# Reordering the attention entry of a two-layer encoder: key slabs, query slabs, scores and two norm sums

## The chip, the cores and the metric

The kernel runs on all eight cores of one Trainium2 chip. Every core computes 64 of the 512 output frames, with no exchange between cores, so all eight run the same program on their own frames. The metric is the device time in microseconds of the slowest core. One execution was also profiled, and the profile shows its slowest core, core 4.

## The reference

```python
def rmsnorm(x, w):
    y = xf * lax.rsqrt(jnp.mean(xf * xf, axis=-1, keepdims=True) + EPS)
    return y * w
# layer 0: mamba2 mixer, then conv-FFN, each "sandwiched" by a norm ahead and one behind
h = h + rmsnorm(mamba2_mixer(rmsnorm(h, a_norm_pre), ...), a_norm_post)
h = h + rmsnorm(conv_ffn(rmsnorm(h, f_norm_pre[0]), ...), f_norm_post[0])
# shared keys and values, once
kv = rmsnorm(h, kv_norm) @ w_kv + b_kv            # 1024 -> 2 * 256
# layer 1: queries, sliding-window attention with sinks, then conv-FFN
q = rmsnorm(h, b_norm_pre) @ w_q + b_q            # 1024 -> 1024, 16 heads of 64
s = q k^T / 8, masked; p = softmax([s, sink])[..., :-1]
h = h + rmsnorm((p @ v) @ w_o + b_o, b_norm_post)
h = h + rmsnorm(conv_ffn(rmsnorm(h, f_norm_pre[1]), ...), f_norm_post[1])
```

All is float32, with 1024 channels.

## The kernel before

Channels lie on partitions, frames along the free dimension. The 1024 channels of the stream `h` are eight tiles of 128 (`KT` = 8). Weights come as slabs of 128x1024 (512 KB), in a fixed order, into a ring of 22 places; SP issues each load when the place's former slab has been used (`slab_used`, which PE counts up at the end of a slab). Each engine runs its own program written out by hand, in order, and the programs meet at semaphores. A float32 matmul shows as two records.

Two places are touched by the change.

**Behind the mixer (boundary 0).** PE ends the output projection (`tail_rows`, L424). Tile by tile ACT squares the result (`mix_squares`, L895, counts up `bsq_done`), and DVE adds the eight squares into `post_sums` (L1316, seven additions, `post_added`). PE then sums over partitions by a matmul with a matrix of ones (`post_squares`, L461), ACT makes the inverse root (`rsqrt`, L715 and L716), DVE scales and adds to the stream (`boundary`, L1301 and L1307) and ACT writes the first tile of the next input (`next_parts`, L921), with which PE starts the FFN's first slabs (L471). In between, PE runs `keep_clock(WARM[1])`: ten matmuls of ones with ones (L286) whose result nobody reads, "keepers" below.

**Ahead of the attention (boundary 1).** The queries are computed early, from parts of the input that need no norm: six query slabs (`query_slab`, L511) run while ACT and DVE finish the norm behind the FFN, and POOL adds squares. Then PE runs the two key slabs side by side (`first_slabs` with `kv`, L502; step by step as the tiles `hk` come from ACT), then `pre_squares(1, NV)` (L466), the sum from which ACT makes `rpre`. Then come query slab 6, `scores(0)` and `scores(1)` (L536), query slab 7, the two value slabs (L502), `scores(2)`, `v_tokens` (L544 and L545) and the rest of the attention. DVE needs `rpre` for everything that follows: `queries(0)` (L1396 to L1402, queries 0 to 3, gives `qz_done` 1 and 2), `kv_scale` (L1384), `masked_max` (L1409 to L1416), `queries(1)` (slabs 4 to 7, waits for slab 7), `normalise` (L1420 to L1423). ACT adds the bias of keys and values (`kv_bias`, L970, `kv_done`) and takes the exponentials (`exp_scores`, L980). `scores(0)` needs `qz_done` 1 and `kv_done` 1; `scores(1)` needs `qz_done` 2 and `kv_scaled` 2; `v_tokens` needs `kv_done` 4 and `masked` 2.

Of the kernel before, what the change touches and what calls it, by code (L numbers as in the profile page):

```python
# [15 lines left out]
KT = DM // P  # L16
# [34 lines left out]
KS0 = KV0 + Q_FIRST  # L51
# [6 lines left out]
SUM_STEP = 8  # L58
FIRST_BANKS = (2, 0, 1, 7, 4, 5)

WARM = (9, 10, 4, 8, 2, 10)
LATE = 4
SUMS_AT = (256, 0)
SCORE_BANKS = ((7, 0), (1, 4), (7, 0), (1, 4))
# [121 lines left out]
def pool_program(k, pool):  # L186
    pool.memset(k.ones[:, :], 1.0).then_inc(k.ones_set, 1)
    pool.wait_ge(k.ones_set, 1)
    pool.affine_select(out=k.ident[:, :], in_=k.ones[:, :], compare_op=ALU.is_equal, fill=0.0,
                       base=0, pattern=[[1, P]], channel_multiplier=-1).then_inc(k.consts_ready, 1)  # L190
    pool.affine_select(out=k.tri[:, :], in_=k.ones[:, :], compare_op=ALU.is_ge, fill=0.0,
                       base=0, pattern=[[1, P]], channel_multiplier=-1).then_inc(k.consts_ready, 1)

    def add_squares(t, width):
        for c in range(1, KT):
            pool.wait_ge(k.bsq_done, 16 * t + KT + c + 1)
            if c > 1:
                pool.wait_ge(k.bsq_added, t * (KT - 1) + c - 1)
            before = k.stream_sums[:, 0:width] if c > 1 else k.sqs[:, 0, 0:width]
            pool.tensor_tensor(k.stream_sums[:, 0:width], before, k.sqs[:, c, 0:width], ALU.add).then_inc(k.bsq_added, 1)  # L200

    pool.wait_ge(k.slab_used, U0)
    pool.memset(k.o2[:, :, NQ:P], 0.0).then_inc(k.padded, 1)
    pool.memset(k.hs1[:, :, NQ:P], 0.0).then_inc(k.padded, 1)
    add_squares(0, NU)
    for m in range(1, KT):
        pool.wait_ge(k.bsq_done, 16 + m + 1)
        if m > 1:
            pool.wait_ge(k.post_added, KT - 1 + m - 1)
        before = k.post_sums[:, 0:NV] if m > 1 else k.sqs[:, 0, 0:NV]  # L210
        pool.tensor_tensor(k.post_sums[:, 0:NV], before, k.sqs[:, m, 0:NV], ALU.add).then_inc(k.post_added, 1)
    add_squares(1, NV)
# [12 lines left out]
def pe_program(k, pe):  # L225
    ps = k.ps
# [36 lines left out]
    def first_slabs(jobs, parts_done, base, also=None, skew=0, lead=0):  # L263

        for step in range(KT + lead + skew * (len(jobs) - 1)):
            if step < KT:
                pe.wait_ge(parts_done, base + step + 1)
            if also:
                also(step)
            for j, (n, bank, block) in enumerate(jobs):  # L270
                c = step - lead - skew * j
                if not 0 <= c < KT:
                    continue
                if c == 0:
                    slab_ready(n)
                last = block(n, c, bank)
                if c == KT - 1:
                    last.then_inc(k.slab_used, 1)
# [178 lines left out]

    def post_squares(t, width):

        pe.wait_ge(k.post_added, (t + 1) * (KT - 1))  # L460
        pe.matmul(ps[:, 0, SUMS_AT[t]:SUMS_AT[t] + width], k.ones[:, :], k.post_sums[:, 0:width], start=True, stop=True).then_inc(k.sq_summed, 1)  # L461

    def pre_squares(t, width):

        pe.wait_ge(k.bsq_added, t * (KT - 1) + KT - 1)
        pe.matmul(ps[:, 7, 0:width], k.ones[:, :], k.stream_sums[:, 0:width], start=True, stop=True).then_inc(k.sq_summed, 1)  # L466
# [18 lines left out]
    for kk in range(FT - 2):  # L485
        pe.wait_ge(k.f_lo_done, kk + 1)
        pe.wait_ge(k.dlo_done, kk + 1)
        for m in range(KT) if kk else (6, 7, *last_up):
            if kk == 0 and m in last_up[::2]:
                pe.wait_ge(k.u_done, FT - 2 + last_up.index(m) // 2)  # L490
            last = down_block(kk, m, kk == 0, False)
# [3 lines left out]
    for m in range(KT):  # L495
        last = down_block(FT - 2, m, False, False)
# [5 lines left out]
    kv = lambda n, c, bank: pe.matmul(ps[:, bank, 0:NV], weights(n, c), k.hk[:, c, :], start=(c == 0), stop=(c == KT - 1))  # L502

    def query_slab(t):

        n = KV0 + t if t < Q_FIRST else KV0 + t + 2
        slab_ready(n)
        for c in range(KT):
            if t == 0:
                pe.wait_ge(k.q_part_done, c + 1)  # L510
            last = pe.matmul(ps[:, QUERY_BANKS[t // 4] + t % 4 // 2, t % 2 * 2 * NQ:(t % 2 + 1) * 2 * NQ], weights(n, c), k.apart[:, c, :],  # L511
                             start=(c == 0), stop=(c == KT - 1))
        last.then_inc(k.slab_used, 1)
# [4 lines left out]
    post_squares(1, NV)  # L518
    for t in range(1, Q_FIRST):
        query_slab(t)  # L520
    first_slabs([(KS0, 0, kv), (KS0 + 1, 1, kv)], k.part_done, KT, None, 1)
    pre_squares(1, NV)

    def scores(u):

        kt, h = u // 2, u % 2
        pe.wait_ge(k.qz_done, u + 1)
        pe.wait_ge(k.kv_done, kt + 1)
        if u == 1:
            pe.wait_ge(k.kv_scaled, 2)  # L530
        if u >= 2:
            pe.wait_ge(k.masked, u - 1)
        if u == 3:
            pe.wait_ge(k.vtok_done, 1)
        for t in range(4):
            last = pe.matmul(ps[0:NQ, SCORE_BANKS[u][t // 2], (t % 2) * NV:(t % 2 + 1) * NV], k.qz[:, kt * 4 + t, h, :], k.kp[:, kt, :],  # L536
                             start=True, stop=True)
        last.then_inc(k.scores_ready, 1)
# [56 lines left out]
                last.then_inc(k.half_ready, 1)  # L595

    query_slab(6)
    scores(0)
    scores(1)
    query_slab(7)  # L600
    pe.wait_ge(k.qz_done, 2)
    for i in range(2):
        slab(VS0 + i, 2 + i, kv)
    scores(2)
# [50 lines left out]
    for ct in range(1, CT1):  # L655
        if ct >= 3:
            pe.wait_ge(k.u1_done, ct - 2)
        for i in range(4):
            n = U1 + 4 * ct + i
            slab_ready(n)  # L660
            for c in range(KT):
                last = pe.matmul(ps[:, ct % 3, i * P:(i + 1) * P], weights(n, c), k.hs1[:, c, :], start=(c == 0), stop=(c == KT - 1))  # L662
# [25 lines left out]
    for ct in range(2):  # L688
        for p in range((FT - LATE) // 2, FT // 2):
            if ct == 0:  # L690
                pair_ready(p)
            last = down_pair(p, ct)
# [366 lines left out]
def dve_program(k, dve):  # L1059
    ps = k.ps  # L1060
# [247 lines left out]
            if c + 1 < KT:  # L1308
                scaled(c + 1)

    for m in range(1, KT):
        dve.wait_ge(k.bsq_done, m + 1)
        if m > 1:
            dve.wait_ge(k.post_added, m - 1)
        before = k.post_sums[:, 0:NU] if m > 1 else k.sqs[:, 0, 0:NU]
        dve.tensor_tensor(k.post_sums[:, 0:NU], before, k.sqs[:, m, 0:NU], ALU.add).then_inc(k.post_added, 1)  # L1316
# [61 lines left out]
    def kv_scale(i):  # L1378
        if i < 2:
            dve.wait_ge(k.slab_used, KS0 + i + 1)  # L1380
        else:
            dve.wait_ge(k.slab_used, VS0 + i - 1)
            dve.wait_ge(k.kv_done, i - 1)
        dve.tensor_tensor(k.kvs[i % 2][:, :], ps[:, (0, 1, 2, 3)[i], 0:NV], k.rpre[:, 0:NV], ALU.mult).then_inc(k.kv_scaled, 1)  # L1384


    def queries(kt):
        dve.wait_ge(k.slab_used, KV0 + (4, KT + 2)[kt])
        if kt:
            dve.wait_ge(k.qz_done, 2)  # L1390
        bank = QUERY_BANKS[kt]
        src = ps[:, bank:bank + 2, 0:4 * NQ].rearrange("p b (i q) -> p b i q", i=2)

        for dst, at, r in ((k.qs, 0, k.rpre[:, NV - NQ:NV]), (k.qs2, NQ, k.rqboth[:, :])):
            for j in range(2):
                own.done(dve.tensor_tensor(dst[:, 2 * j:2 * j + 2, :], src[:, j, :, at:at + NQ], mid(r, 2), ALU.mult))  # L1396
        own.wait()
        own.link(dve.tensor_tensor(k.qs[:, :, :], k.qs[:, :, :], k.qs2[:, :, :], ALU.add))
        b = k.par[:, COL["b_q"] + 4 * kt:COL["b_q"] + 4 * kt + 4].rearrange("p (i o) -> p i o", o=1)
        for h in range(2):  # L1400
            r = slice(64 * h, 64 * h + 64)
            dve.tensor_tensor(k.qz[r, 4 * kt:4 * kt + 4, h, :], k.qs[r, :, :], b[r, :, :].to_broadcast([64, 4, NQ]), ALU.add).then_inc(k.qz_done, 1)  # L1402


    def masked_max(u):
        dve.wait_ge(k.scores_ready, u + 1)
        kt, h = u // 2, u % 2
        for i, bank in enumerate(SCORE_BANKS[u]):
            own.done(dve.tensor_tensor(k.probs[u][:, 2 * i:2 * i + 2, :], ps[0:NQ, bank, 0:2 * NV].rearrange("p (i t) -> p i t", i=2),  # L1409
                                       mid(k.amask[:, :], 2), ALU.add))  # L1410
        own.wait()
        dve.tensor_reduce(out=k.rmax[u][:, :], in_=k.probs[u][:, :, :], axis=AX_X, op=ALU.max).then_inc(k.masked, 1)
        dve.wait_ge(k.masked, u + 1)
        sink = k.nsink[:, kt * 8 + h * 4:kt * 8 + h * 4 + 4]
        own.link(dve.scalar_tensor_tensor(out=k.nmax[u][:, :], in0=k.rmax[u][:, :], scalar=-(CH ** -0.5), in1=sink, op0=ALU.mult, op1=ALU.min))
        dve.tensor_tensor(k.dsink[u][:, :], k.nmax[u][:, :], sink, ALU.subtract).then_inc(k.nmax_done, 1)  # L1416
# [17 lines left out]

    dve.wait_ge(k.qz_zeroed, 1)
    own.link(dve.tensor_tensor(k.rqboth[:, :], k.rpost[:, NV - NQ:NV], k.rpre[:, NV - NQ:NV], ALU.mult))
    queries(0)
    kv_scale(0)
    kv_scale(1)
    masked_max(0)  # L1440
    masked_max(1)
    queries(1)
    normalise(0)
    kv_scale(2)
    normalise(1)
    kv_scale(3)
    masked_max(2)
    masked_max(3)
    normalise(2)
# [335 lines left out]
```

## Time and profile before

| | |
|---|---|
| time, median of 3 runs | 647.13 us (646.67 to 647.55) |
| profiled execution: time, span of its slowest core | 647.05 us, 645.3 us |
| spans of cores 0 to 7 | 642.6, 643.2, 643.5, 642.2, 645.3, 644.3, 643.7, 643.1 us |
| `scores(0)` and `scores(1)` on PE, cores 0 to 7 | 2.79, 2.79, 2.79, 2.79, 4.26, 4.46, 4.46, 4.40 us |
| PE busy | 625.2 us, 97% of the span |
| DVE, ACT, POOL busy | 362.5, 279.9, 13.9 us |
| memory read | 120.43 MB |

PE is busy nearly all the time, so what counts is where PE stands still or runs slowly. The two score groups are the same work on every core; their length differs because the granted clock does. The time of the execution is 1.75 us more than the span of its slowest core.

### The profile page before, as it was taken

The numbers are of one execution on the slowest core, as the hardware profiler recorded it, in microseconds if no ns is written. First come the engines' busy times: TensorE is split into PE (matmuls) and PEld (weight loads), VectorE is DVE, ScalarE is ACT, GpSimd is POOL, SyncE is SP. The second block draws the span as 40 slices with busy tenths as digits, with TensorE's granted clock in tenths as the row PEclk, the third lists the DMA queues.
The fourth block names the chain that finished last, engine by engine and source line by source line (L and its number), as shares of the span: only waits on it lengthen the run. The fifth ranks groups of instructions, "written<-read, shape, count | busy, mean of one in ns | idle before, by whom it ended". The sixth has DMA issues, their size and how long they took to land.

```text
span 645.3 us, 10282 instructions; the slowest of 8 cores (642.2 to 645.3 us)
## 1 busy us (share of the span) xinstructions
PE 625.2 (97%) x3999; PEld 570.6 (88%) x3999; DVE 362.5 (56%) x820; ACT 279.9 (43%) x606; POOL 13.9 (2%) x30
## 2 busy tenths in 40 slices
PE   6999999999999999999999999999998999999995
PEld 5798889898888989899999999999997789999951
DVE  3778876869696866401554544575573833423322
ACT  4558656564747364301633222455462431322321
POOL 0000000000000000000200000000031000000000
PEclk9999999999999999999999999999999999999998
DMA  8835625152524333485376666667779919999940
GB/s 234 287 97 168 162 87 183 59 196 54 175 85 145 103 126 102 161 289 193 117 265 200 197 201 200 202 214 227 230 214 320 316 45 290 317 291 301 297 157 17
DMA packets 38090, 121.41 MB, mean 188 GB/s; under 512 B 4536, under 2 KB 9050, under 8 KB 38042
## 3 DMA queue, kind: packets, MB, share of 16 engines
q1 hardware_dynamic: 33674, 116.49, 55.6%
q10 hardware_dynamic: 4368, 4.26, 2.5%
q8 instruction: 32, 0.52, 0.4%
q14 instruction: 16, 0.13, 0.1%
HBM read 120.43 MB, written 0.31 MB: 187 GB/s over the span
## 4 chain that ended last, share of the span: by engine, by line
PE 87%; DVE 7%; ACT 2%; issue 1%; DMA 1%; SPq 0%; POOL 0%; DVEq 0%; POOLq 0%
PE ps L471 18%; PE ps L662 11%; PE ps L243 9%; PE ps L235 6%; PE ps L236 6%; PE ps L237 6%; PE ps L482 5%; PE ps L415 4%; PE ps L668 3%; PE ps L590 2%; PE ps L483 2%; PE ps L511 1%; PE ps L339 1%; PE ps L321 1%; PE ps L639 1%
## 5 line engine op out<-in xcount | busy, mean ns | idle before, releaser
L235 PE MATMUL ps<-hs,whi 128*128 128x512 f32 x192 | 78.3, 408 | 0.0
L471 PE MATMUL ps<-hs,raw 128*128 128x194 f32 x464 | 77.6, 327 | 0.1
L471 PEld LDWEIGHTS ps<-hs,raw 128*128 128x128 f32 x464 | 76.3, 189 | 0.7 <-ACT hs L921 0.6
L236 PE MATMUL ps<-hs,whi 128*128 128x512 f32 x192 | 75.4, 393 | 0.0
L237 PE MATMUL ps<-hs,wlo 128*128 128x512 f32 x192 | 75.4, 392 | 0.0
L1114 DVE SCALAR_TENSOR_TENSOR cacc<-xbc,par,cacc 128x511 f32<-128x511 f32 (+3 forms) x96 | 63.9, 666 | 6.2 <-ACT cacc L776 3.9
L243 PE MATMUL ps<-hw,raw 128*128 128x194 f32 (+1 forms) x384 | 65.8, 328 | 0.0
L243 PEld LDWEIGHTS ps<-hw,raw 128*128 128x128 f32 x384 | 64.0, 189 | 0.6
L482 PE MATMUL ps<-f,dhi 128*128 128x384 f32 x176 | 50.4, 360 | 0.2 <-DVE dlo L1333 0.2
L947 ACT ACTIVATE cv<-u,par 128x192 f32<-128x192 f32 x44 | 21.7, 540 | 53.3 <-DVE u L1339 53.3
L483 PE MATMUL ps<-f,dlo 128*128 128x192 f32 x176 | 44.1, 250 | 0.0
L235 PEld LDWEIGHTS ps<-hs,whi 128*128 128x128 f32 x192 | 36.3, 189 | 8.0 <-issue 0.5
L237 PEld LDWEIGHTS ps<-hs,wlo 128*128 128x128 f32 x192 | 36.3, 189 | 7.9
L236 PEld LDWEIGHTS ps<-hs,whi 128*128 128x128 f32 x192 | 36.4, 189 | 7.4 <-issue 0.2
L471 PE MATMUL ps<-hs,more 128*128 128x194 f32 x240 | 40.0, 327 | 0.0
L471 PEld LDWEIGHTS ps<-hs,more 128*128 128x128 f32 x240 | 39.6, 189 | 0.0
L1350 DVE SCALAR_TENSOR_TENSOR cv<-u,par,cv 128x192 f32<-128x192 f32 x88 | 31.8, 415 | 9.2 <-ACT cv L947 9.2
L220 DVE TENSOR_TENSOR wlo<-raw,whi 128x1024 fp32r<-128x1024 f32 x24 | 29.3, 1220 | 12.9 <-ACT whi L710 12.9
L776 ACT ACTIVATE cacc<-xbc,par 128x512 f32<-128x512 f32 (+1 forms) x32 | 23.8, 745 | 28.8 <-DVE xbc L1103 15.4
L483 PEld LDWEIGHTS ps<-f,dlo 128*128 128x128 f32 x176 | 33.6, 191 | 0.0
L482 PEld LDWEIGHTS ps<-f,dhi 128*128 128x128 f32 x176 | 33.0, 188 | 0.4 <-issue 0.4
L1339 DVE TENSOR_TENSOR u<-ps,rpre 128x388 f32<-128x388 f32 x22 | 12.3, 560 | 35.9 <-PE ps L471 30.2
(252 smaller groups left out, 1041.7 us busy)
## 6 DMA issues: line engine op xcount, KB each, us to landing
raw<-in_slabs SPq DMA_DIRECT2D x132, 512.0 KB, 5.5
more<-in_slabs SPq DMA_DIRECT2D x50, 512.0 KB, 4.9
further<-in_slabs SPq DMA_DIRECT2D x34, 512.0 KB, 6.9
csb<-cs_scratch ACTq DMA_DIRECT2D x8, 514.0 KB, 4.3
h<-in_x SPq DMA_DIRECT2D x8, 256.0 KB, 9.0
par<-in_par SPq DMA_DIRECT2D x1, 306.0 KB, 10.1
rows<-in_rows SPq DMA_DIRECT2D x1, 256.0 KB
out<-down SPq DMA_DIRECT2D x2, 128.0 KB, 2.3
```

What stands on the lines that cost most here:

```text
L220: eng.tensor_tensor(k.wlo[i % HALVES][:, :], k.raw[PLACES[n][0]], k.whi[i % HALVES][:, :], ALU.subtract).then_inc(k.lo_ready(n)[0], 1)
L235: pe.matmul(ps[:, bank, :], wh, k.hs[:, c, 0, :], start=(c == 0), stop=False)
L236: pe.matmul(ps[:, bank, :], wh, k.hs[:, c, 1, :], start=False, stop=False)
L237: return pe.matmul(ps[:, bank, :], wl, k.hs[:, c, 0, :], start=False, stop=(c == KT - 1))
L243: return pe.matmul(ps[:, bank, 0:src.shape[1]], weights(n, c), src, start=(c == 0), stop=(c == KT - 1))
L415: last = pe.matmul(ps[:, m, 0:width], weights(n, m), src, start=False, stop=False)
L471: up = lambda n, c, bank: pe.matmul(ps[:, bank, 0:NU], weights(n, c), k.hs0[:, c, :], start=(c == 0), stop=(c == KT - 1))
L482: pe.matmul(ps[:, m, 0:2 * NV], wh, k.f0[:, kk, :, :].rearrange("p s t -> p (s t)"), start=start, stop=False)
L483: return pe.matmul(ps[:, m, 0:NV], wl, k.f0[:, kk, 0, :], start=False, stop=stop)
L662: last = pe.matmul(ps[:, ct % 3, i * P:(i + 1) * P], weights(n, c), k.hs1[:, c, :], start=(c == 0), stop=(c == KT - 1))
L1114: ins = dve.scalar_tensor_tensor(out=dst, in0=src, scalar=col(k, "a_conv", (3 - s) * 32 + tile), in1=dst, op0=ALU.mult, op1=ALU.add)
L1350: ins = dve.scalar_tensor_tensor(out=k.cv[q][:, v, :], in0=k.u[q][:, v, 2 - s:NU - s], scalar=w, in1=k.cv[q][:, v, :], op0=ALU.mult, op1=A ...
```

## The change

The norm's sum `pre_squares(1, NV)` moves from behind the second key slab to between the two; these are no longer run side by side, and the first waits for all eight tiles of its input. Query slab 7 moves ahead of the scores. On DVE the first key scale goes ahead of `queries(0)`, and `queries(1)` ahead of the first `masked_max`; the value scales move up with it by one place each. At boundary 0 DVE adds only seven of the eight squares (six additions), and PE sums the last square by a second matmul into the same bank. `WARM[1]`, the keepers at boundary 0, goes from 10 to 6. The order of the weight slabs is unchanged.

```diff
-WARM = (9, 10, 4, 8, 2, 10)
+WARM = (9, 6, 4, 8, 2, 10)
...
-            pool.wait_ge(k.post_added, KT - 1 + m - 1)
+            pool.wait_ge(k.post_added, KT - 2 + m - 1)
...
-        pe.wait_ge(k.post_added, (t + 1) * (KT - 1))
-        pe.matmul(ps[:, 0, SUMS_AT[t]:SUMS_AT[t] + width], k.ones[:, :], k.post_sums[:, 0:width], start=True, stop=True).then_inc(k.sq_summed, 1)
+        pe.wait_ge(k.post_added, KT - 2 + t * (KT - 1))
+        last = pe.matmul(ps[:, 0, SUMS_AT[t]:SUMS_AT[t] + width], k.ones[:, :], k.post_sums[:, 0:width], start=True, stop=(t == 1))
+        if t == 0:
+            pe.wait_ge(k.bsq_done, KT)
+            last = pe.matmul(ps[:, 0, SUMS_AT[t]:SUMS_AT[t] + width], k.ones[:, :], k.sqs[:, KT - 1, 0:width], start=False, stop=True)
+        last.then_inc(k.sq_summed, 1)
...
-    first_slabs([(KS0, 0, kv), (KS0 + 1, 1, kv)], k.part_done, KT, None, 1)
+    pe.wait_ge(k.part_done, 2 * KT)
+    slab(KS0, 0, kv)
     pre_squares(1, NV)
+    slab(KS0 + 1, 1, kv)
...
     query_slab(6)
+    query_slab(7)
     scores(0)
     scores(1)
-    query_slab(7)
-    pe.wait_ge(k.qz_done, 2)
...
-    for m in range(1, KT):
+    for m in range(1, KT - 1):
         dve.wait_ge(k.bsq_done, m + 1)
...
+    kv_scale(0)
     queries(0)
-    kv_scale(0)
     kv_scale(1)
+    queries(1)
     masked_max(0)
     masked_max(1)
-    queries(1)
+    kv_scale(2)
     normalise(0)
-    kv_scale(2)
+    kv_scale(3)
     normalise(1)
-    kv_scale(3)
     masked_max(2)
```

## Rows read from the trace of the kernel before

**Rows 1.** The page's head.
```profile
span 645.3 us, 10282 instructions; the slowest of 8 cores (642.2 to 645.3 us)
```
**Rows 2.** Core 4 by stretch: busy time of PE, PEld, DVE, ACT, POOL; clock; DMA.
```profile
476.00:478.00 2.00, 1.76 (x15) 1.45 (x13) 1.79 (x6) 1.31 (x4) 1.57 (x4) 1.00 0.11 18
498.00:500.00 2.00, 1.85 (x6) 1.46 (x7) 0.00 (x0) 0.35 (x2) 0.00 (x0) 0.50 1.03 307
510.00:512.00 2.00, 1.01 (x8) 0.64 (x7) 2.00 (x4) 0.48 (x2) 0.00 (x0) 1.00 1.06 342
540.00:560.00 20.00, 20.00 (x181) 20.00 (x180) 8.04 (x31) 6.19 (x15) 0.00 (x0) 1.00 0.96 308
```
**Rows 3.** Timeline of PE, core 4, from the key slabs on (start, length).
```profile
488.00 5.36 PE L502 MATMUL ps<-hk,more 128*128 128x192 f32 x32
493.20 0.49 PE L466 MATMUL ps<-sq,ones 128*128 128x192 f32 x2
493.52 1.96 PE L511 MATMUL ps<-apart,more 128*128 128x132 f32 x16
498.15 4.26 PE L536 MATMUL ps<-kp,qz 128*66 128x192 f32 x16 [2.66 <-ACT kp L970]
502.25 1.96 PE L511 MATMUL ps<-apart,raw 128*128 128x132 f32 x16
504.05 5.36 PE L502 MATMUL ps<-hk,raw 128*128 128x192 f32 x32
511.71 0.30 PE L544 MATMUL ps<-ident,vp 128*128 128x128 f32 x1 [0.99 <-ACT vp L970]
514.58 0.66 PE L573 MATMUL ps<-pta,vtok 128*64 128x264 f32 x2
```
**Rows 4.** Timeline of PE, core 0: the first scores.
```profile
496.69 2.79 PE L536 MATMUL ps<-kp,qz 128*66 128x192 f32 x16 [2.66 <-ACT kp L970]
```
**Rows 5.** Timeline of PE, then of the weight loads (PEld), core 4, boundary 0.
```profile
305.70 0.60 PE L461 MATMUL ps<-sq,ones 128*128 128x194 f32 x2 [0.82 <-DVE sq L1316]
306.13 2.39 PE L286 MATMUL ps<-ones 128*128 128x128 f32 x20
308.55 9.27 PE L471 MATMUL ps<-hs,raw 128*128 128x194 f32 x52
305.70 0.30 PEld L461 LDWEIGHTS ps<-sq,ones 128*128 128x128 f32 x2 [1.12 <-DVE sq L1316]
```
**Rows 6.** Timeline of ACT, core 4, boundary 0 first, then the attention's entry.
```profile
304.92 0.33 ACT L895 ACTIVATE sqs<-ps 128x194 f32<-128x194 f32 x1 [0.33 <-PE ps L424]
306.33 0.42 ACT L715 ACTIVATE rpost<-ps,eps 128x194 f32<-128x194 f32 x1 [1.08 <-PE ps L461]
487.44 0.46 ACT L921 ACTIVATE hk<-h,par 128x192 f32<-128x192 f32 x1 [0.29 <-DVE h L1307]
493.72 0.42 ACT L715 ACTIVATE rpre<-ps,eps 128x192 f32<-128x192 f32 x1 [5.58 <-PE ps L466]
507.48 0.19 ACT L982 ACTIVATE esink<-dsink 66x4 f32<-66x4 f32 x1
511.11 0.45 ACT L970 ACTIVATE vp<-kvs,par 128x192 f32<-128x192 f32 x1 [1.08 <-DVE kvs L1384]
```
**Rows 7.** Timeline of DVE, core 4: boundary 0, then the attention's entry.
```profile
304.62 0.36 DVE L1316 TENSOR_TENSOR sq<-sq,sqs 128x194 f32<-128x194 f32 x1 [0.30 <-ACT sqs L895]
500.98 1.02 DVE L1409 TENSOR_TENSOR probs<-ps,amask 66x384 f32<-66x384 f32 x2 [3.21 <-PE ps L536]
503.29 1.01 DVE L1409 TENSOR_TENSOR probs<-ps,amask 66x384 f32<-66x384 f32 x2
505.60 0.50 DVE L1396 TENSOR_TENSOR qs<-ps,rpre 128x132 f32<-128x132 f32 x2
507.92 0.16 DVE L1420 TENSOR_TENSOR den<-psum,esink 66x4 f32<-66x4 f32 x1
```
**Rows 8.** Waits of SP's DMA queue: total us, times, longest.
```profile
SPq L148 <- PE ps L662: 59.5, 40, 3.2
```

## The prediction, made before the changed kernel was run

> **What bounds the kernel now.** I read the page's head first: the slowest core spans 645.3 us [rows 1], and the profiled execution took 647.05 us, 1.75 us more; the median of the three timed runs is 647.13. The sum below is made against 647.05. Over most of the kernel PE never stops (20.00 of 20.00 us busy between 540 and 560 [rows 2]), so I looked for the places where it does stop, by PE's timeline, and then at ACT and DVE there.
>
> At the attention's entry PE ends query slab 6 at about 495.33 (16 records from 493.52; the same 16 records of slab 7 hold PE from 502.25 to 504.05, that is 1.80), and then idles 2.66 us until `kv_bias` gives the keys [rows 3]. The chain that it waits for begins with the norm's sum at 493.20, behind both key slabs. After this idle time the granted clock is 0.50 [rows 2], which is 1.2 GHz, and the two score groups take 4.26 us; on core 0 the same idle time of 2.66 us was followed by no fall, and there they take 2.79 [rows 4]. So the idle place costs 2.66 to 2.82 us on every core, and 1.47 more on this one, where the clock falls; by the length of the scores it falls on cores 4 to 7 and not on 0 to 3. A second, smaller stop of 0.99 us stands ahead of `v_tokens` at 511.71 [rows 3].
>
> At boundary 0 PE waits 0.82 us for the last DVE addition [rows 5], fills the scaling chain with keepers until about 308.5, and starts the FFN at 308.55 when ACT delivers the first tile.
>
> **The change, part by part: attention entry.** Times are those of core 4 in the profile.
>
> *Key slabs.* The first one waits for all eight tiles. The eighth ends at 487.44 + 0.46 = 487.90 [rows 6], and PE starts there at 488.00 [rows 3]; the wait costs 0.0, with a cover of 0.1 us. If the tiles came later, PE and the norm's sum behind it would be late by as much; bound 0 to 0.3. The two slabs take 5.2 us, one takes 2.6. So the sum runs at 490.60 instead of 493.20, and ACT's root at 491.12 instead of 493.72 [rows 6]: 2.60 us sooner.
>
> *Query slab 7* runs at 495.33 instead of behind the scores, and ends at 497.13. This is the work that hides the chain. In the old order the scores started 4.43 us after the root began (493.72 to 498.15), with `queries(0)` and both key scales in between; with the root at 491.12 this gives 495.55, so the scores find everything ready at 497.13. `kv_scale(0)` going first moves key and query by a third of a microsecond at most, 1.5 us are to spare. The removed wait on `qz_done` is inside that of `scores(1)`: nothing.
>
> *Scores.* With no idle time ahead of them the clock stays at 2.4 GHz. In the old order PE got from the scores to the next slab in 502.25 - 498.15 = 4.10 us; less the 1.47 of the fall that is 2.63. Value slabs then start at 497.13 + 2.63 = 499.76 instead of 504.05: **4.29 us**.
>
> *DVE's new order.* `queries(1)` waits for slab 7 and all that DVE has left is queued behind it: the four `masked_max`, the value scales, the normalisations, and behind those ACT's exponentials and PE's `v_tokens`. It starts at about 497.3 and takes 507.92 - 505.60 = 2.32 [rows 7]: 499.62. The first scores are done by then (about 498.9), so `masked_max(0)` starts 0.7 us later than its scores allow. It takes 2.31 (500.98 to 503.29), so the second starts at 501.93. ACT's second exponentials ended at 507.48 + 0.19 = 507.67 in the old trace [rows 6], 4.38 behind that start, so they now end at 506.31. ACT is in order, so both value biases stand behind; one is 0.45 long, and the second starts at about 506.7. `v_tokens` came 511.71 - 511.11 = 0.60 behind it: 507.3. Value slabs end at 499.76 + 5.2 = 504.96 and `scores(2)` at 506.4, so PE idles about 0.9 here, as before (0.99), but for another reason: then it waited for DVE's value scale, now for ACT's exponentials. The gain at `v_tokens` is 511.71 - 507.3 = **4.4 us**. Cheap and dear end: if PE did not wait here, 0.9 more (5.3); if DVE's queue ran 1 us longer, 3.4.
>
> *Behind it.* `mix_values(0)` came 514.58 - 511.71 = 2.87 behind `v_tokens` and so comes at 510.2. It needs the third maximum, before which DVE has from 506.31 one normalisation and one `masked_max`; at no more than 2.31 each, with the last 0.3 of the second not needed, that is 510.6. So it could be late by 0.4 at most; a normalisation is the smaller of the two, and I take nothing. From `scores(3)` on the order of all engines is as before, so the shift stays. Slab 7's weights were requested before 476; between 476 and 478 the DMA engines are at a share of 0.11 [rows 2], so they are in place, and the place that frees sooner asks for a slab of the last FFN, which starts beyond 540.
>
> **Boundary 0.** One DVE addition (0.36) with its handover goes off the chain, one matmul comes on. The sixth addition ends at 304.62 + 0.36 = 304.98 [rows 7]; PE's first sum starts at 305.03 and holds PE for two records of 0.163, to 305.36. The last square ends at 304.92 + 0.33 = 305.25 [rows 6], earlier, so the second matmul starts at 305.36 instead of 305.70: **0.34**. ACT's root came 0.63 behind the start there (306.33). The bounds are 0.1 (the second matmul adds its own load and start, some 0.25) and 0.45 (pipelined as at 493.20, where the root came 0.52 behind). I take 0.35, since the loads behind a wait start only when released: at 305.70 load and matmul start together [rows 5].
>
> The Trainium skill ("TensorE: Matmul & The Clock Gate", section "Step-by-step: what each phase is for") has PE pull weight loads ahead of running matmuls while the matmuls keep their order; by that, the second load is hidden and the term is 0.45. The row of the load that started only at 305.70 speaks against it where a wait stands ahead.
>
> *Keepers.* Twenty records took 2.39; twelve take about 1.5. They now run from about 305.8 to 307.2, and the first tile lets PE go at about 308.2, and ten keepers would have ended at 308.2 too. Cutting them gains 0 to 0.1, and I take nothing; it leaves PE idle for 1.0 us in place of 0.1 (and of 0.82 ahead, which goes). The idle time of 0.99 at 510.7 was followed by no fall, 1.00 in the stretch [rows 2]. Cost 0; if the clock falls, as much as at the scores, 1.5 to 1.7.
>
> I take PE as the bound between the two places, so 0.35 passes on; if not, 0. **Sum:** 0.35 + 4.4 = 4.75; 647.05 - 4.75 = **642.3 us**. The slowest core stays core 4 at 645.3 - 4.75 = 640.55: a core without the fall saves about 1.3 less, 3.45, and the slowest of cores 0 to 3 spans 643.5, which gives 640.05.
>
> **The rivals.**
>
> *A: the clock falls at boundary 0.* For it: 1.0 us of idle behind fewer keepers, and 2.66 us was enough on four of eight cores. Against it: 0.99 us was not. One fall costs 1.6: 643.9. Chance 0.08.
>
> *B: DVE's queue is the bound.* `masked_max(0)` behind `queries(1)` starts the exponentials, both value biases and `v_tokens` later. A DVE or ACT that runs 1 us longer there gives 643.3. For it: my chain ends 0.9 behind PE's. Against: every step has a row. Chance 0.10.
>
> *C: the gain is given back by the weights.* The last FFN takes 308 GB/s at a share of 0.96 [rows 2]; if the DMA engines set its pace, the 4.4 us only make PE wait there: 646.7. Against it: in that stage SP waited 40 times, 59.5 us, for PE to free a place [rows 8], and PE did not wait. Chance 0.05.
>
> *D: slower.* The clock falls at boundary 0 and stays at 1.2 GHz, since PE's first FFN steps come in bits as the tiles arrive. At half rate PE loses 1 us for each 2 us, so past 9.5 us of low clock the 4.75 are eaten; 14 us give 649.3. For it: that stage is PE's alone. Against it: at the scores the fall cost no more than 1.47 us, though PE had come out of 2.66 us of idle time. Chance 0.03.
>
> *E: the change does not do what it says,* because `rpre` comes no sooner: the new wait for all eight tiles eats what the sum gains. It needs 1.5 us of lateness before the scores wait, and the eighth tile has a cover of 0.1 [rows 3, 6]; what would delay it by 1.6 stands in no row. It would give 643 to 644. Chance 0.02.
>
> **The numbers.** The forecast has 0.72. Its own range is 641.3 to 643.2: boundary 0 from 0.1 to 0.45, the wait ahead of `v_tokens` from 0.3 better to 0.5 worse, and the slowest core 0.6 lower if no core is held back at the start as core 4 was. With A, B and E the range is 640.9 to 644.1, which leaves out C, D and the tails. What this kernel's measurement can tell from no change is about 0.2%, 1.3 us: faster holds forecast, A, B, E: 0.92; within, C: 0.05; slower, D: 0.03.
>
> **What the changed profile would show.** PE's records from 488 on without a gap through one key slab, the sum, the other key slab and query slabs 6 and 7 into the scores; the root 2.6 us sooner relative to the first key slab; granted clock 1.00 there on all cores; 2.8 us for both scores; a wait of about 0.9 us ahead of `v_tokens`, released by ACT with the exponentials just ahead. At boundary 0 the root 0.35 us sooner relative to the last square, and 1.0 us of idle PE behind the keepers at clock 1.00. A low clock behind 307, a gap ahead of the scores, or waits of PE for slabs in the last FFN would make the prediction wrong.

## The result and the profile after

The changed kernel takes **642.95 us** (median; 641.73 to 645.98) where the kernel before took 647.10 beside it: 4.15 us less, and a ratio of 0.9937 [0.9919, 0.9956]. The profiled execution takes 642.53 us, 4.52 less than the 647.05 of before; forecast were 642.3 and 4.75. (Ratios, and the means over the eight cores that are given below, leave out executions in which one die ran at a lower clock; the first four experiments ran on a chip that granted most cores a lower clock in stretches, the kernel before too, and of them only readings inside one trace are used.)

The page's head: the slowest core is now core 2, not core 4.

```profile
span 640.8 us, 10267 instructions; the slowest of 8 cores (638.7 to 640.8 us)
```

PE's timeline of core 2, boundary 0 first, then the attention's entry (start, length, in square brackets idle time and what ended it), to be laid beside [rows 3, 5] of the kernel before.

```profile
305.35 0.59 PE L461 MATMUL ps<-sq,ones 128*128 128x194 f32 x2 [0.16 <-DVE sq L1321]
305.78 0.49 PE L464 MATMUL ps<-sqs,ones 128*128 128x194 f32 x2
306.11 1.50 PE L286 MATMUL ps<-ones 128*128 128x128 f32 x12
308.52 9.27 PE L475 MATMUL ps<-hs,raw 128*128 128x194 f32 x52 [0.91 <-ACT hs L926]
...
487.98 2.82 PE L506 MATMUL ps<-hk,more 128*128 128x192 f32 x16
490.64 0.49 PE L470 MATMUL ps<-sq,ones 128*128 128x192 f32 x2
490.96 2.76 PE L506 MATMUL ps<-hk,more 128*128 128x192 f32 x16
...
495.36 1.96 PE L515 MATMUL ps<-apart,raw 128*128 128x132 f32 x16
497.16 2.76 PE L542 MATMUL ps<-kp,qz 128*66 128x192 f32 x16
499.76 5.36 PE L506 MATMUL ps<-hk,raw 128*128 128x192 f32 x32
504.96 1.46 PE L542 MATMUL ps<-kp,qz 128*66 128x192 f32 x8
507.20 0.30 PE L550 MATMUL ps<-ident,vp 128*128 128x128 f32 x1 [0.78 <-ACT vp L975]
...
510.07 0.66 PE L579 MATMUL ps<-pta,vtok 128*64 128x264 f32 x2
```

It is luck that core 2 reaches the first key slab at 487.98 and core 4 did so at 488.00 [rows 3]: the two columns can be laid side by side. From 487.98 on PE runs key slab, sum, key slab, two query slabs, scores and value slabs with no idle time listed, and stops once, for 0.78 us ahead of `v_tokens`. The first `mix_values` (L579) starts at 510.07, before at 514.58 [rows 3].

The weight loads of the two sums at boundary 0 on the same core (before: the last of [rows 5]), and ACT's rows there and at the entry (before: [rows 6]).

```profile
305.35 0.30 PEld L461 LDWEIGHTS ps<-sq,ones 128*128 128x128 f32 x2 [0.46 <-DVE sq L1321]
305.62 0.35 PEld L464 LDWEIGHTS ps<-sqs,ones 128*128 128x128 f32 x2
```

```profile
305.23 0.33 ACT L900 ACTIVATE sqs<-ps 128x194 f32<-128x194 f32 x1 [0.33 <-PE ps L424]
306.31 0.42 ACT L720 ACTIVATE rpost<-ps,eps 128x194 f32<-128x194 f32 x1 [0.75 <-PE ps L464]
...
487.43 0.46 ACT L926 ACTIVATE hk<-h,par 128x192 f32<-128x192 f32 x1 [0.29 <-DVE h L1312]
491.16 0.42 ACT L720 ACTIVATE rpre<-ps,eps 128x192 f32<-128x192 f32 x1 [3.03 <-PE ps L470]
```

The chain of waits between 497 and 508 (start, length, instructions): what the reader is to see is that it leaves PE at 497.34, when query slab 7 is done, goes through DVE and ACT, and comes back to PE only at 507.20.

```profile
497.36 0.91 DVE qs L1401 x4
...
502.07 0.94 DVE probs L1414 x2
...
504.41 1.86 ACT probs L985 x8
506.27 0.10 ACT esink L987
506.37 0.70 ACT vp L975 x2
507.07 0.14 issue
```

Stretches of core 2 (busy time of PE, PEld, DVE, ACT, POOL; clock; DMA share; GB/s; before: [rows 2]) and the wait of SP's queue in the last FFN (before: [rows 8], the same to the digit).

```profile
308.00:310.00 2.00, 1.35 (x6) 0.95 (x7) 1.90 (x6) 1.96 (x6) 0.47 (x1) 1.00 0.98 395
498.00:500.00 2.00, 2.00 (x14) 1.75 (x13) 1.87 (x6) 0.00 (x0) 0.00 (x0) 1.00 1.00 342
...
540.00:560.00 20.00, 20.00 (x181) 20.00 (x181) 8.29 (x35) 6.78 (x17) 0.00 (x0) 1.00 1.00 316
```

```profile
SPq L148 <- PE ps L667: 59.5, 40, 3.2
```

**Where the 4.5 us between the two profiled spans come from** (645.3 on core 4 before, 640.8 on core 2 after). From the first key slab to the first `mix_values`: 514.58 - 488.00 = 26.58 before, 510.07 - 487.98 = 22.09 after, 4.49 less. From the start of the last square at boundary 0 to the first key slab: 488.00 - 304.92 = 183.08 before, 487.98 - 305.23 = 182.75 after, 0.33 less. Behind the first `mix_values`: 645.3 - 514.58 = 130.7 and 640.8 - 510.07 = 130.7, nothing given back. Ahead of the last square core 2 is 0.31 later than core 4 was. 4.49 + 0.33 - 0.31 = 4.51.

The cores of one execution reach the first key slab some 2 us apart (before: 486.15 on core 3 to 488.00 on core 4; after: 485.93 on core 5 to 487.98 on core 2), and which of them are late differs between executions of one kernel. Most of it stands already at boundary 0 (first sum at 303.80 to 305.70 before, 303.30 to 305.35 after), which none of the changed code precedes. The way from there adds to it by chance: from the first sum at boundary 0 to the first key slab it takes 182.3 or 183.2 us on the cores of before, 182.6 to 182.7 on all eight cores of this execution, and 182.7 or 183.5 in a second profile of the changed kernel (e13 below, six cores of eight at 183.5). So there are two lengths, 0.8 to 0.9 us apart, with no fall of the clock between them in e13; what decides between them is open. Cores 4 and 2, compared above, both had the shorter one. So the local stretch, first key slab to first `mix_values`, is the finer measure, and the experiments are read by it as well as by their medians. Before, it was 25.27 us on cores 0 to 3 and 25.87 to 26.59 on cores 4 to 7; after, 22.08 to 22.11 on all eight. A core without the fall of the clock gains 3.18, core 4 gains 4.49.

### The profile page after: what moved, and what is told of

The parts are those of the page before. It is cut to its first block, busy times and chain, and to the rows that moved or that the text cites. A ratio compares the mean times of both kernels' runs of the same rounds, so it can differ in the third digit from the quotient of the medians.

```text
span 640.8 us, 10267 instructions; the slowest of 8 cores (638.7 to 640.8 us)
## 1 busy us (share of the span) xinstructions
PE 623.2 (97%) x3993; PEld 569.6 (89%) x3993; DVE 362.3 (57%) x819; ACT 279.6 (44%) x606; POOL 14.0 (2%) x30
## 4 chain that ended last, share of the span: by engine, by line
PE 87%; DVE 6%; ACT 3%; DMA 2%; issue 1%; SPq 0%; POOL 0%; DVEq 0%; POOLq 0%
PE ps L475 18%; PE ps L667 11%; PE ps L243 9%; PE ps L237 6%; PE ps L236 6%; PE ps L235 6%; PE ps L486 5%; PE ps L415 4%; PE ps L673 3%; PE ps L596 2%; PE ps L487 2%; PE ps L515 2%; DMA raw<-in_slabs 2%; PE ps L339 1%; PE ps L321 1%; PE ps L644 1%
```

## The experiments

Theory: PE's stop ahead of the scores caused both its idle time and the fall of the clock; the sum between the key slabs and query slab 7 ahead of the scores take it away together, DVE's new order keeps `v_tokens` from being late, and boundary 0 gives a third of a microsecond. Rivals: the new order of DVE matters little; the fall has another cause than the idle time; one part does it all; boundary 0 costs or gains more than its rows say.

### Four kernels on a slower chip

Here the kernel before itself took 673.51 us (671.54 to 697.36), and the differences that were looked for drown in that.

**e1_entry_only**, the changed kernel with boundary 0 as before:

```diff
-WARM = (9, 6, 4, 8, 2, 10)
+WARM = (9, 10, 4, 8, 2, 10)
-        pe.wait_ge(k.post_added, KT - 2 + t * (KT - 1))
+        pe.wait_ge(k.post_added, (t + 1) * (KT - 1))
...
-    for m in range(1, KT - 1):
+    for m in range(1, KT):
```

> The changed kernel with boundary 0 as before (seven DVE additions, one sum, ten keepers); only the attention's entry is changed. If the two parts add up as in the prediction, it saves 4.4 us against the kernel before and is 0.35 slower than the changed kernel: about 642.7 on a core like that of the profile before. Rival, that fewer keepers let the clock fall in some executions and so make the changed kernel's times spread (641.7 to 646.0): then this one spreads less and its median is no slower than the changed kernel's.

**e2_boundary_only**, the kernel before with the change of boundary 0 alone (the same lines the other way round):

> The kernel before with boundary 0 alone changed (six DVE additions, the last square summed by PE, six keepers). Additive theory: 0.35 us less than before, 646.75; granted clock 1.00 behind the keepers on every core. Rival (clock falls at boundary 0): some cores show 0.50 after 307 and 1.5 us more, so 646.5 to 648.5 and a wide spread.

**e3_ten_keepers**, the changed kernel with ten keepers:

```diff
-WARM = (9, 6, 4, 8, 2, 10)
+WARM = (9, 10, 4, 8, 2, 10)
```

> The changed kernel with ten keepers in place of six. Keepers off the path: the same median as the changed kernel within 0.3 us, PE's idle time behind them down from 0.9 to about 0.5 us. Rival (the idle time behind six keepers lets the clock fall): 0.5 to 1.5 us faster in the median and no execution above 643.

**e0_changed_again**, the changed kernel unaltered:

> The changed kernel itself, beside the others on the same chip: 642.3 to 643.0 in the median. If its spread comes from clock falls at a place that can be seen, one or two cores show 0.50 somewhere between 300 and 520; if it comes from the start of the kernel, the fall lies in the first 20 us.

Measured: 673.55, 677.69, 675.25 and 673.64 us. None of these tells anything of a difference of 4 us; the first, second and fourth were run again on another chip (below), the third was not. One reading inside e3's trace holds, PE's timeline of core 1 at boundary 0:

```profile
302.72 0.60 PE L461 MATMUL ps<-sq,ones 128*128 128x194 f32 x2 [0.16 <-DVE sq L1321]
303.16 0.49 PE L464 MATMUL ps<-sqs,ones 128*128 128x194 f32 x2
303.49 2.39 PE L286 MATMUL ps<-ones 128*128 128x128 f32 x20
305.90 5.33 PE L475 MATMUL ps<-hs,raw 128*128 128x194 f32 x28
```

With ten keepers PE has no idle time ahead of the FFN, and from the first sum to the FFN's first matmul pass 305.90 - 302.72 = 3.18 us; with six, 308.52 - 305.35 = 3.17. The keepers only fill a wait that ends with ACT's first tile. Cutting them neither gained nor, at 0.91 us of idle time and a clock of 1.00 behind it, cost anything.

### Both parts apart, on one chip with the whole

Beside 23 runs of the kernel before (647.13 us).

**e13_changed_again**, the changed kernel once more:

> The changed kernel itself beside the three others on one chip: 4.4 to 4.8 us faster than before; no core at 0.50 between 20 and 630 us.

643.15 us, ratio 0.9945 [0.9928, 0.9962]: 3.98 less, below the 4.4 to 4.8 that were expected. No core shows a clock of 0.50 between 20 and 630 us. A finer measure than the slowest core is the mean span of all eight, averaged over the executions: 640.08 us against 643.98 before, 3.90 less, with a standard error of 0.13.

**e11_entry_only**, the kernel of e1:

> The changed kernel with boundary 0 as before (seven DVE additions, one sum, ten keepers). Additive theory: 0.35 us slower than the changed kernel, and the last square to the root's start 1.41 us in place of 1.08. Rival, fewer keepers cost at boundary 0: equal or faster than the changed kernel.

643.23 us, 0.994 [0.9928, 0.9952]; mean span 640.40; local stretch 22.09 as in the whole. PE's row there is again that of before, a wait of 0.82 (compare [rows 5]):

```profile
305.71 0.59 PE L461 MATMUL ps<-sq,ones 128*128 128x194 f32 x2 [0.82 <-DVE sq L1317]
```

**e12_boundary_only**, the kernel of e2:

> The kernel before with boundary 0 alone changed. Additive theory: 0.35 us less than before, which is within what the measurement can tell; in the trace the root starts 1.08 us behind the start of the last square in place of 1.41, clock 1.00 behind 307 on all cores. The attention's entry as before, idle time 2.66 and a fall on some cores. Rival, a fall of the clock behind six keepers: 0.50 behind 307 on some cores and 1.5 us more.

646.99 us, 1.0005 [0.9979, 1.003]; mean span 643.79. ACT's rows of core 4 at boundary 0, and the clock at the scores (0.50 from 499 on):

```profile
304.46 0.33 ACT L899 ACTIVATE sqs<-ps 128x194 f32<-128x194 f32 x1 [0.33 <-PE ps L424]
305.54 0.42 ACT L719 ACTIVATE rpost<-ps,eps 128x194 f32<-128x194 f32 x1 [0.75 <-PE ps L464]
...
498.00:500.00 2.00, 1.76 (x6) 1.33 (x7) 0.00 (x0) 0.44 (x2) 0.00 (x0) 0.61 1.15 322
```

The root comes 1.08 us behind the start of the last square, as in the changed kernel, and 1.41 before [rows 6]. So the entry makes the whole difference that can be measured, and boundary 0 makes 0.33 us in the rows, which is too small for these medians in either direction. The mean spans agree with it and don't settle it: 0.32 less in the whole than in e11, 0.19 less here than before, with standard errors of 0.16 and 0.18. The clock behind 307 is 1.00 on all eight cores. At the scores, where this kernel stops as before, the clock fell on cores 1, 3, 4 and 6: four of eight again, but not the same four.

### Is it the idle time that brings the clock down?

**e8_gap_filled**, the kernel before with eleven keepers in the stop ahead of the scores, nothing else:

```diff
     query_slab(6)
+    keep_clock(11, 4)
     scores(0)
```

> The kernel before with 11 keepers between query slab 6 and the first scores, where PE had idled for 2.66 us; nothing else. If the low clock at the scores was caused by that idle time: clock 1.00 there on all cores, both score groups in 2.8 us on all, and the slowest core 1.5 us better: 645.6 against 647.1. Rival, the fall has another cause, or keepers collide with what follows: no change, 647, or slower by their overhang of up to 0.3 us.

646.38 us against 647.32, 0.9993 [0.9976, 1.0009]. PE's timeline of core 4, and the clock:

```profile
496.30 2.62 PE L286 MATMUL ps<-ones 128*128 128x128 f32 x22
499.12 2.79 PE L536 MATMUL ps<-kp,qz 128*66 128x192 f32 x16 [0.21 <-ACT kp L971]
...
498.00:500.00 2.00, 1.79 (x15) 1.51 (x14) 0.72 (x3) 0.80 (x2) 0.00 (x0) 1.00 1.04 399
```

With the stop filled no core falls: the scores take 2.79 on all eight and the local stretch is 25.27 on all eight, the number of the cores without the fall. The executions that were not profiled say the same: the mean granted clock of the eight cores is 0.9956 to 0.9968 in the ten of this kernel and 0.9936 to 0.9955 in the 21 of before. The idle time is the cause of the fall, that is shown. The mean span of the eight cores is 643.34 us against 643.95, 0.61 less with a standard error of 0.14, so the fall costs something on average. What it costs the kernel's time isn't settled: of the 1.3 us that the fall cost core 4 (26.58 - 25.27) the time gains 0.94 by the medians and 0.5 by the ratio, with an interval from 0.6 lost to 1.6 gained, in which no gain at all is possible too.

### Which move at the entry does it?

**e10_sum_moved_alone**, the kernel before with boundary 0's change and the sum between the key slabs; query slab 7 stays behind the scores, and DVE keeps its old order:

```diff
-    first_slabs([(KS0, 0, kv), (KS0 + 1, 1, kv)], k.part_done, KT, None, 1)
+    pe.wait_ge(k.part_done, 2 * KT)
+    slab(KS0, 0, kv)
     pre_squares(1, NV)
+    slab(KS0 + 1, 1, kv)
```

> The kernel before with boundary 0 changed and, at the attention's entry, only the norm's sum moved between the two key slabs; query slab 7 stays behind the scores and DVE keeps the old order. If the sum's move and query slab 7's move are two ways to hide the same chain (each alone would do): the root comes 2.5 us sooner, PE idles 0.2 us ahead of the scores in place of 2.66, no clock falls there, v_tokens waits 1.4 us for DVE's late value scale and comes 0.9 to 1.0 us later than in the changed kernel; 643.9, 3.4 faster than before. Rival, the two moves add up, so that the sum's move alone gives the 0.45 us that it was worth beside query slab 7: 646.5.

643.11 us, 0.9941 [0.9929, 0.9954], beside the same 23 runs as e13 with 0.9945. PE's timeline of core 4:

```profile
495.19 2.79 PE L542 MATMUL ps<-kp,qz 128*66 128x192 f32 x16
...
507.43 0.30 PE L550 MATMUL ps<-ident,vp 128*128 128x128 f32 x1 [1.16 <-ACT vp L976]
```

The local stretch is 22.72 (487.58 to 510.30), and both score groups take 2.79 us on all eight cores. The sum alone takes the stop and the fall away; the rest of the entry's change adds 0.63 us locally, which the medians don't resolve (mean span 640.48 against 640.08 in e13, 0.40 more with a standard error of 0.16).

**e4_keys_together**, the changed kernel with the key slabs side by side and the sum behind them as before (the four lines above the other way round); query slab 7 and DVE in the new order:

> The changed kernel with the two key slabs side by side again and the norm's sum behind both; query slab 7 stays ahead of the scores and DVE keeps the new order. If query slab 7 alone hides the chain: the root comes 2.55 us later than in the changed kernel, the scores still start without idle time (the last thing they need is ready 0.1 us ahead), only queries(1) starts some 0.45 us later, and so v_tokens: 0.45 us slower than the changed kernel, 3.9 us faster than before. Rival, the sum's move is what pays: 2.5 us slower than the changed kernel, with that much idle time ahead of the scores.

643.41 us against 647.32, 0.9942 [0.9927, 0.9956]. PE's timeline of core 4, with ACT's root:

```profile
493.74 0.49 PE L470 MATMUL ps<-sq,ones 128*128 128x192 f32 x2
494.26 0.42 ACT L718 ACTIVATE rpre<-ps,eps 128x192 f32<-128x192 f32 x1 [5.58 <-PE ps L470]
...
497.66 2.76 PE L540 MATMUL ps<-kp,qz 128*66 128x192 f32 x16
...
508.06 0.30 PE L548 MATMUL ps<-ident,vp 128*128 128x128 f32 x1 [1.13 <-ACT vp L973]
```

Here the sum is as late as ever, and still the scores start without a stop: query slab 7 covers the root, and the first key scale ahead of `queries(0)` shortens the chain. From the root to the scores it is 497.66 - 494.26 = 3.40 us, where it was 4.43 before (493.72 to 498.15 [rows 3, 6]). The local stretch is 22.40 (488.54 to 510.94). So the sum's move and the moves of slab 7 with DVE's order are substitutes: either gives 2.55 or 2.87 of the 3.18 us, both together only 0.3 to 0.6 more. What the two together bring could not have been seen by adding them up.

**e5_dve_old_order**, the changed kernel with DVE's old order:

```diff
-    kv_scale(0)
     queries(0)
+    kv_scale(0)
     kv_scale(1)
-    queries(1)
     masked_max(0)
     masked_max(1)
-    kv_scale(2)
+    queries(1)
     normalise(0)
-    kv_scale(3)
+    kv_scale(2)
     normalise(1)
+    kv_scale(3)
```

> The changed kernel with DVE's old order (queries(0) first, queries(1) behind both masked_max, value scales behind the normalisations). If DVE's queue decides when v_tokens comes: v_tokens 2.4 us later than in the changed kernel, released by the value bias behind a late value scale; scores(2) 0.4 us later; 2.4 us slower than the changed kernel, 2.0 to 2.4 faster than before. Rival, the order on DVE does not matter (or queries(1) ahead of masked_max(0) costs): equal to the changed kernel or faster by up to 0.8.

647.24 us, 1.0014 [0.9995, 1.0033]: as slow as the kernel before. PE's timeline of core 3, and the clock:

```profile
509.22 0.30 PE L550 MATMUL ps<-ident,vp 128*128 128x128 f32 x1 [2.71 <-ACT vp L975]
...
511.58 2.13 PE L542 MATMUL ps<-kp,qz 128*66 128x192 f32 x8
513.65 0.66 PE L579 MATMUL ps<-pta,vtok 128*64 128x264 f32 x2
...
510.00:512.00 2.00, 2.00 (x19) 1.92 (x18) 0.81 (x3) 1.48 (x5) 0.00 (x0) 0.50 0.97 330
```

`v_tokens` comes 21.40 us behind the first key slab (509.22 - 487.81 on core 3) instead of 19.22. That is the stop of before in another place: then 2.66 us of idle PE that ended 10.15 us behind the first key slab [rows 3], now 2.71 us ahead of `v_tokens`, and behind it the clock falls to 0.50, 1.2 GHz, on four of eight cores (1, 2, 3 and 5; `scores(3)` 2.13 us, and 1.49 on core 0, which didn't fall). A delay of 2.4 us was foreseen and 2.2 came; the fall wasn't foreseen. On core 3 the two together lengthen the local stretch by 25.84 - 22.09 = 3.75 us, and the kernel's time loses all that the change gained. The execution that was profiled has the shortest mean span of the twelve (642.8 us against 643.1 to 645.3) and the highest mean clock (0.9944 against 0.9914 to 0.9942), so in the others the clock was lower still; where, no trace shows. In e10, with the same old order of DVE, slab 7 stands behind the scores, these start 7.6 us behind the first key slab instead of 9.2, the stretch is only 0.63 us longer than in the changed kernel, and no clock falls. So with the sum moved, slab 7's move without DVE's new order costs 24.27 - 22.72 = 1.55 us locally, and the fall besides. e5 turns back three moves on DVE at once, and DVE's new order alone, with PE as before, was not run.

### Away with the last stop

**e9_key_slab_last** goes after the 0.78 us ahead of `v_tokens`, whose chain starts when query slab 7 ends. The second key slab is moved behind slab 7, so that the queries' second half is begun 2.4 us sooner (6.95 instead of 9.38 us behind the first key slab); on DVE the second key scale follows both halves of the queries, and the slabs are concatenated in the new order of use (the slab numbers that only follow from it are not shown):

```diff
     pre_squares(1, NV)
-    slab(KS0 + 1, 1, kv)
...
     query_slab(7)
+    slab(KS0 + 3, 1, kv)
     scores(0)
...
     queries(0)
-    kv_scale(1)
     queries(1)
+    kv_scale(1)
     masked_max(0)
...
-        q_slabs[:Q_FIRST], kv_slabs[:2], q_slabs[Q_FIRST:], kv_slabs[2:],
+        q_slabs[:Q_FIRST], kv_slabs[:1], q_slabs[Q_FIRST:], kv_slabs[1:],
```

> The changed kernel with the second key slab moved behind query slabs 6 and 7 (weights stored in that order), so that DVE can do queries(1) before the first scores end; DVE does queries(0), queries(1), the second key scale, then masked_max(0). If DVE's and ACT's queue is what v_tokens waits for (0.78 us in the changed kernel), that wait shrinks to 0.0 to 0.2: 0.6 to 0.8 us faster than the changed kernel, 5.2 faster than before. Rival, v_tokens is held by the value slabs' own end: no change against the changed kernel.

**641.8 us** (641.49 to 642.09), 0.9916 [0.9902, 0.993]: the fastest of all; e4 took 643.41 on the same chip. PE's timeline of core 3:

```profile
488.50 2.82 PE L506 MATMUL ps<-hk,more 128*128 128x192 f32 x16
...
495.08 2.76 PE L506 MATMUL ps<-hk,raw 128*128 128x192 f32 x16
...
505.48 1.46 PE L541 MATMUL ps<-kp,qz 128*66 128x192 f32 x8
506.78 0.27 PE L549 MATMUL ps<-ident,vp 128*128 128x128 f32 x1
...
509.62 0.66 PE L578 MATMUL ps<-pta,vtok 128*64 128x264 f32 x2
```

`v_tokens` follows `scores(2)` with no wait, and the local stretch is 509.62 - 488.50 = 21.12, 0.97 less than in the changed kernel. DVE now waits 0.94 us for the scores instead of PE for DVE and ACT: from the first key slab to the first `mix_values` no idle time of PE is listed, so here PE has become the bound again. The changed kernel itself was not run on this chip.

| first key slab to first `mix_values`, core without the fall | us |
|---|---|
| before | 25.27 |
| changed, DVE's old order (e5) | 24.27 |
| sum moved alone (e10) | 22.72 |
| slab 7 and DVE's order, sum behind both key slabs (e4) | 22.40 |
| changed | 22.09 |
| changed, second key slab behind slab 7 (e9) | 21.12 |

## Why the prediction was right

It was right in sign and mechanism; 642.95 and, in the pair of profiled executions, 642.53 stand against 642.3. One term, the worth of the fall of the clock, was too big, and one step on DVE too cautious.

**Key slabs and sum: right.** Forecast for a core that starts at 488.00: sum 490.60, root 491.12. Measured 490.64 and 491.16. The eighth tile ends at 487.43 + 0.46 = 487.89 and PE starts at 487.98, so the new wait for all eight cost nothing, with the same cover of 0.1; rival E, that the root would come no sooner, falls with the root's row.

**Scores and value slabs: right, with a wrong step inside.** Forecast 497.13 and 499.76, measured 497.16 and 499.76, at a clock of 1.00 on every core. That the stop caused the fall is shown by e8. But more than the forecast 1.5 us were to spare for the scores: in e4 the sum is 2.5 us later and they still start without a stop. The step behind it, that the first key scale ahead of `queries(0)` moves the keys by a third of a microsecond at most, was too small: it took at least 4.43 - 3.40 = 1.03 us off the chain from the root to the scores. So the prediction needed the sum's move beside slab 7, where e4 and e10 show that either takes the stop away without the other.

**DVE's order: right.** Forecast: `queries(1)` at 497.3 and `masked_max(1)` at 501.93, the exponentials done at 506.31, `v_tokens` at 507.3 behind an idle time of about 0.9 ended by ACT. Measured 497.36, 502.07 in the chain, 506.37, 507.20 and 0.78, ended by ACT's value bias with the exponentials just ahead. Rival B had the right place, since the chain of waits runs on DVE and ACT from 497.36 to 507.07 and e9 gains 0.97 by starting it sooner; it had the wrong size, for it needed a queue 1 us longer than the rows gave.

**Behind it: right.** `mix_values(0)` forecast at 510.2, measured at 510.07; the tail of 130.7 us is unchanged, the last FFN runs at 20.00 of 20.00 us, and SP's waits are [rows 8] to the digit. Rival C, the gain given back by the weights, falls.

**Boundary 0: right sum, one step wrong.** The term was 0.35, measured 1.41 - 1.08 = 0.33. The second matmul was put right behind the first, 0.33 after its start, because the last square was thought to be done by then. The square was done (305.23 + 0.33 = 305.56), but the matmul came 0.43 after: its load starts only at 305.62, just behind the square, when the first matmul has all but ended, and the matmul 0.16 behind its load. What this costs comes back behind it, for the root follows the second matmul in 0.53 us, not in the 0.63 assumed. By the Trainium skill ("TensorE: Matmul & The Clock Gate", section "Step-by-step: what each phase is for") the load is pulled ahead of the running matmul, and the term would be the prediction's 0.45; here, where the wait for the last square was still open, the load came 0.27 behind the first load, with the first matmul still running; the term is nearer to that of the row.

**Keepers: right.** Forecast 1.0 us of idle time at a clock of 1.00, measured 0.91 and 1.00; e3 shows that ten of them would have ended at the same place. Rivals A and D, a fall at boundary 0, show on none of the 24 cores of the changed kernel's two profiles and of e12's.

**The mis-sized term: the fall of the clock in the entry's 4.4.** The sum was made for core 4, fall included, and passed on whole: 4.75. Core 4 did gain it: its stretch went from 26.58 to 22.09, and 0.33 went at boundary 0. But the time is that of the slowest of eight cores, and a core that never fell gains 3.18 + 0.33 = 3.51 only. Core 4 was the slowest before because it was both late at the first key slab and caught by the fall; with the fall gone the slowest is whichever core is latest at the first key slab, here core 2 with 640.8. The prediction kept core 4 as the slowest and worked out 640.05 for the latest of cores 0 to 3; it took their lateness for fixed, though it differs between executions. In medians the gain is 4.15, and 3.98 in e13, whose interval from 2.5 to 4.7 us just leaves out 4.75. By these medians the fall was worth about 4.15 - 3.51 = 0.6 and 3.98 - 3.51 = 0.5 us to the kernel, not the 1.3 that it cost core 4. This is an estimate: the intervals are wider than these differences, and e8, which takes away the fall alone, has 0.5 by its ratio and 0.94 by its medians. That the mean of the eight cores lost 0.61 to the fall is the firm part.

Two slips in the prediction's numbers change nothing in this: its worse terms, 0.25 at boundary 0 and 0.5 at `v_tokens`, put the upper end of its own range at 643.05 and not at 643.2; and rival D takes 1.47 us for the most that a fall cost, where cores 5 and 6 lost 4.46 - 2.79 = 1.67 in the scores.

## What to carry to other kernels

Where the time is that of the slowest of several cores, cost a penalty that only some cores pay by what it adds to the maximum, not to the core that is on the page; a stretch between two fixed instructions, read on every core, separates the two. A stop of PE can be moved and not removed when work is pulled ahead of it and the engine that feeds the next stop keeps its old order, as in e5: ask of each reordering which chain ends last next, and give that chain its input first. And try the parts apart before believing their sum: two moves that hide the same wait are worth little more than one.

## What the runs showed of the hardware

**The same idle time lets the clock fall on some cores and not on others.** Idle times of 2.66 to 2.71 us were followed by a fall to 0.50 on cores 4 to 7 (before), 1, 3, 4 and 6 (e12) and 1, 2, 3 and 5 (e5), and by none on the other four each time; those of 0.77 to 1.17 us (changed, e4, e10) by none on any core. So a stop of that length can't be costed as one number per core; half the cores paid 0.6 to 1.6 us for it (the local stretch: 25.87 to 26.59 against 25.27 before, 25.33 to 25.84 against 24.26 in e5).

**A third level of the clock.** On the first chip PE ran at 0.81 in stretches on cores 2 to 7; core 2 of e1, one stretch and the core's mean:

```profile
516.00:527.00 11.00, 11.00 (x68) 10.85 (x67) 3.75 (x14) 1.69 (x4) 0.00 (x0) 0.81 1.01 339
...
core 2: 671.7 us, clock 0.939
```

PE is as busy there as in the stretch from 540 of the changed kernel's profile above, where the clock is 1.00 and all eight cores run the same matmuls. The Trainium skill ("TensorE: Matmul & The Clock Gate", section "Seeing it yourself") has a current limiter take a whole die to 13/16, which is 0.81, once three of its cores run dense matmuls, and hold it for as long as the load lasts. The level agrees. That it takes the whole die and stays is not what this execution shows: cores 0 and 1 have a mean of 0.989 and 0.987 beside 0.939 and 0.938 on cores 2 and 3 of the same die, and core 2 is back at 1.00 between 550 and 598. On another chip the record does have a whole die at this level: means of 0.811 to 0.820 on cores 0 to 3 and of 0.992 to 0.997 on cores 4 to 7, in one execution of e12. And the profile of the changed kernel shows that busy cores alone don't bring it about. What makes one chip do it is open.
